# Smaller first pieces of input and weights, and two attention-gate loads moved ahead in the order of TensorE

## The diff under test

The input, before in three pieces of 512, 512 and 1024 KB, comes in four of 256, 256, 512 and 1024 KB; the first two weight units, before in two pieces of 512 KB, come in three of 256, 256 and 512 KB. Each piece is an array of its own in memory, and the pieces of input and weights alternate. The semaphores follow. In the program order of TensorE the first gate load (GA 0) moves ahead of the turning of the queries, and the second (GA 1) ahead of the product with the key weights.

```diff
@@ -107,7 +107,8 @@
 N_LOADS = len(LOADS)
 UNIT_END = [max([u for u, x in enumerate(UNITS) if x[0] <= l] + [-1]) + 1 for l in range(N_LOADS)]
 X_LOADS = [l for l, (name, _) in enumerate(LOADS) if name == "x"]
-X_PIECES = ((0, 2), (2, 2), (4, 4))
+X_PIECES = ((0, 1), (1, 1), (2, 2), (4, 4))
+W_PIECES = ((0, 512), (512, 512), (1024, 1024))
 X_PIECE_OF = [p for p, (_, n) in enumerate(X_PIECES) for _ in range(n)]
 
 
@@ -125,7 +126,7 @@
 W_COUNT = [len([i for i in range(u + 1) if W_SLOT[i] == W_SLOT[u]]) for u in range(len(UNITS))]
 
 
-def build(nc, wts, w_first, w_kv, xp0, xp1, xp2, w_gate, w_small, prm_d, cst_d, gf_d, out):
+def build(nc, wts, w_kv, wp0, wp1, wp2, xp0, xp1, xp2, xp3, w_gate, w_small, prm_d, cst_d, gf_d, out):
     with ExitStack() as ctx:
         def sb(name, shape, dt=F32):
             return ctx.enter_context(nc.sbuf_tensor(name, shape, dt))
@@ -233,7 +234,7 @@
 
         raw_in = [sem(f"raw_in{i}") for i in range(RAW_SLOTS)]
         x_in = [sem(f"x_in{i}") for i in range(len(X_PIECES))]
-        first_in = sem("first_in")
+        first_in = [sem(f"first_in{i}") for i in range(2)]
         last_in = [sem(f"last_in{i}") for i in range(2)]
         first_half, first_ready = sem("first_half"), sem("first_ready")
         prm_in, cst_in, g_in, small_in, gf_in, x_own_ready, stored = (
@@ -411,15 +412,14 @@
                 k, n = X_PIECES[i]
                 l = X_LOADS[k // 4]
                 sync.dma_start(raw_slot(l)[:, 512 * (k % 4):512 * (k % 4 + n)].rearrange("p (k n) -> p k n", k=n),
-                               (xp0, xp1, xp2)[i]).then_inc(x_in[i], 16)
-
-            first = UNITS[0][2]
+                               (xp0, xp1, xp2, xp3)[i]).then_inc(x_in[i], 16)
+
             sync.dma_start(prm[:, :], prm_d).then_inc(prm_in, 16)
-            load_x(0)
-            sync.dma_start(raw_slot(0)[:, 0:first], w_first[0, :, :]).then_inc(first_in, 16)
-            load_x(1)
-            sync.dma_start(raw_slot(0)[:, first:2 * first], w_first[1, :, :]).then_inc(raw_in[0], 16)
-            load_x(2)
+            for i in range(3):
+                load_x(i)
+                at, n = W_PIECES[i]
+                sync.dma_start(raw_slot(0)[:, at:at + n], (wp0, wp1, wp2)[i]).then_inc((*first_in, raw_in[0])[i], 16)
+            load_x(3)
             load(3)
             sync.dma_start(cst[:, :], cst_d).then_inc(cst_in, 16)
             load(4)
@@ -458,7 +458,7 @@
                                         channel_multiplier=1).then_inc(eye_step, 1)
             pool.wait_ge(prm_in, 16)
             for i in range(2):
-                for p in ((0, 1), (2,))[i]:
+                for p in ((0, 1, 2), (3,))[i]:
                     pool.wait_ge(x_in[p], 16)
                 own_x = raw_slot(X_LOADS[i]).rearrange("p (k n) -> p k n", k=4)[:, :, FIRST_OWN:SEQ]
                 nc.gpsimd.tensor_tensor(x_g1[:, 4 * i:4 * i + 4, :], own_x,
@@ -548,7 +548,7 @@
             act.wait_ge(prm_in, 16)
             for i in range(2):
                 x_hi(i)
-                act.wait_ge(first_in, 16)
+                act.wait_ge(first_in[i], 16)
                 cols = slice(512 * i, 512 * i + 512)
                 nc.scalar.activation(w_part(0, 0)[:, cols], unit_raw(0)[:, cols], ACT.Copy).then_inc(
                     (first_half, w_half)[i], 1)
@@ -562,7 +562,7 @@
             act.wait_ge(sp_step, 1)
             nc.scalar.activation(spw[:, 1, :], spw[:, 0, :], ACT.Exp).then_inc(sp_exp, 1)
             for i in range(4):
-                act.wait_ge(x_in[min(i, 2)], 16)
+                act.wait_ge(x_in[(1, 2, 3, 3)[i]], 16)
                 nc.scalar.activation(sq[:, 2 * i:2 * i + 2, :].rearrange("p k n -> p (k n)"),
                                      raw_slot(X_LOADS[i // 2])[:, 1024 * (i % 2):1024 * (i % 2) + 1024],
                                      ACT.Square).then_inc(sq_ready, 1)
@@ -1156,19 +1156,19 @@
                 ins = mm(ps[OWN:P, B_Q, 256:512], qaT[:, k, :], wqs[:, k, :], start=False, stop=k == 1)
             ins.then_inc(q_done, 1)
             lru_gates(5)
+            pe.wait_ge(y_ready, 1)
+            x_rows_by("GA", 0, 512, 4)
             pe.wait_ge(q_tok_ready, 1)
             for j in range(PAIRS):
                 ins = nc.tensor.transpose(ps[:, B_Q, P * j:P * j + P], q_tok[:, P * j:P * j + P], ident)
             ins.then_inc(qT2_done, 1)
-            pe.wait_ge(y_ready, 1)
-            x_rows_by("GA", 0, 512, 4)
+            x_rows_by("GA", 1, 512, 4)
             pe.wait_ge(qbd_ready, 2)
             pe.wait_ge(latT_ready, 1)
             for m in range(PAIRS):
                 ins = mm(ps[:, B_QLAT, P * m:P * m + P], wk[:, m, :], q_bd[:, m, :], start=True, stop=True)
             ins.then_inc(qlat_done, 1)
 
-            x_rows_by("GA", 1, 512, 4)
             lru_gates(6)
             x_rows_by("GA", 2, 512, 4)
             x_rows_by("GA", 3, 512, 4)
@@ -1383,12 +1383,11 @@
     halves = np.arange(P)[None, :] // OWN == np.arange(2)[:, None]
     gf = np.concatenate([halves.astype(np.float32), inp["final_g"].reshape(2, 512)], axis=1)
     xT = inp["x"][0].T.reshape(KD, P, SEQ).transpose(1, 0, 2)
-    w_first = np.ascontiguousarray(wts[0].reshape(P, 2, -1).transpose(1, 0, 2))
-    shared = {"wts": wts, "w_first": w_first, "w_kv": w_kv, "w_gate": w_gate, "w_small": small, "prm": prm, "gf": gf}
+    shared = {"wts": wts, **{f"wp{i}": np.ascontiguousarray(wts[0, :, at:at + n]) for i, (at, n) in enumerate(W_PIECES)}, "w_kv": w_kv, "w_gate": w_gate, "w_small": small, "prm": prm, "gf": gf}
     maps = [dict(shared, **{f"xp{i}": np.ascontiguousarray(xT[:, k:k + n, tokens_of(c)]) for i, (k, n) in enumerate(X_PIECES)},
                  cst=constants(c)) for c in range(CORES)]
     args = [nc.dram_tensor(f"in_{n}", maps[0][n].shape, F32, kind="ExternalInput").ap()
-            for n in ("wts", "w_first", "w_kv", "xp0", "xp1", "xp2", "w_gate", "w_small", "prm", "cst", "gf")]
+            for n in ("wts", "w_kv", "wp0", "wp1", "wp2", "xp0", "xp1", "xp2", "xp3", "w_gate", "w_small", "prm", "cst", "gf")]
     out = nc.dram_tensor("out", (P, 512), F32, kind="ExternalOutput").ap()
     build(nc, *args, out)
     r = _run(nc, [{f"in_{n}": a for n, a in m.items()} for m in maps], core_ids=list(range(CORES)))
```

## The computation

```python
h = rmsnorm(x, norm1_g[l])
proj = h @ w_in[l]          # q_a | kv_a | k_rope | lru_x | lru_y | gate_logits
attn = mla_mixer(q_a, kv_a, k_rope_raw, ...) @ w_o_attn[l]
rec = rglru_bidir(lru_x, conv_w[l], ...)
rec = (jax.nn.gelu(lru_y) * rec) @ w_o_lru[l]
gates = jax.nn.sigmoid(gate_logits)
merged = gates[..., :D_MODEL] * attn + gates[..., D_MODEL:] * rec
x = x + merged @ w_out[l]
h2 = rmsnorm(x, norm2_g[l])
x = x + (jax.nn.silu(h2 @ w_ffn_gate[l]) * (h2 @ w_ffn_up[l])) @ w_ffn_down[l]
return rmsnorm(x, final_g)
```

## Baseline

| | |
|---|---|
| time, median of 2 runs | 211.53 us (210.63 to 212.44) |
| the profiled execution's own time | 211.48 us |
| its span on the slowest core (core 3) | 209.7 us (202.5 to 209.7 over the cores) |
| mean granted TensorE clock, core 3 | 0.840 |
| TensorE busy | 198.9 us, 95% |
| VectorE, ScalarE, GpSimd busy | 78.4, 78.2, 28.0 us |
| moved by DMA | 62.34 MB, 297 GB/s over the span |
| chain that ended last | PE 83%, ACT 6%, DVE 4%, DMA 4% |

### One profiled run, no edit

How to read it: one execution, slowest core, us unless ns; L and a number is a source line. 1 busy time by engine, 2 the same in 40 slices (tenths; PEclk the granted TensorE clock), 3 DMA queues, 4 the chain that set the end, 5 groups by cost and what they waited for, 6 DMA issues and landing times.

```text
span 209.7 us, 2414 instructions; the slowest of 8 cores (202.5 to 209.7 us)
## 1 busy us (share of the span) xinstructions
PE 198.9 (95%) x930; PEld 104.6 (50%) x930; DVE 78.4 (37%) x154; ACT 78.2 (37%) x135; POOL 28.0 (13%) x64
## 2 busy tenths in 40 slices
PE   8599999999999979999999999899999999999991
PEld 8478888995475432232584343233323333476330
DVE  1287747795121998136997130200010101011102
ACT  2368961245985994389622010103010100030001
POOL 6051011364501233001021000010000000000000
PEclk9979888888888876888888888888888888999998
DMA  5999999999999998699899999999999999995001
GB/s 78 308 327 333 337 326 367 334 327 350 344 344 338 347 338 278 205 345 336 247 298 330 344 336 338 333 358 342 333 347 347 344 348 334 359 336 208 0 0 50
DMA packets 9376, 62.34 MB, mean 297 GB/s; under 512 B 1170, under 2 KB 1298, under 8 KB 2324
## 3 DMA queue, kind: packets, MB, share of 16 engines
q1 hardware_dynamic: 9364, 62.19, 88.3%
HBM read 61.92 MB, written 0.26 MB: 297 GB/s over the span
## 4 chain that ended last, share of the span: by engine, by line
PE 83%; ACT 6%; DVE 4%; DMA 4%; issue 1%; SPq 0%; POOL 0%; DVEq 0%; ACTq 0%
PE ps L1246 21%; PE ps L1101 17%; PE ps L1011 12%; PE ps L1267 9%; PE ps L1077 6%; PE ps L1087 5%; DMA raw<-in_w_first 4%; PE ps L1198 2%; PE ps L1188 2%; PE ps L1217 1%; PE ps L1186 1%; PE ps L1113 1%; ACT lru L603 1%; ACT lru L597 1%; DVE st L911 1%
## 5 line engine op out<-in xcount | busy, mean ns | idle before, releaser
L1011 PE MATMUL ps<-x_hl,w_hi 128*128 128x512 f32 x64 | 22.1, 448 | 2.6 <-ACT w_hi L553 2.6
L1246 PE MATMUL ps<-late,mix 128*64 128x512 f32 (+2 forms) x144 | 23.1, 475 | 0.2 <-DVE mix L955 0.2
L1077 PE MATMUL ps<-xc,gw 128*128 128x512 f32 x32 | 18.2, 715 | 0.0
L1011 PEld LDWEIGHTS ps<-x_hl,w_hi 128*128 128x128 f32 x64 | 14.3, 225 | 5.6 <-issue 2.8
L1246 PEld LDWEIGHTS ps<-late,mix 128*64 128x64 f32 x144 | 9.9, 146 | 12.2 <-issue 10.9
L1101 PE MATMUL ps<-late,xg 128*64 128x512 f32 x48 | 13.5, 707 | 0.0
L707 ACT ACTIVATE s_buf<-ps,st 128x512 f32<-128x512 f32 (+1 forms) x3 | 2.0, 654 | 29.4 <-PE ps L1246 29.3
L593 ACT ACTIVATE lru<-ps,hb 128x512 f32<-128x512 f32 x16 | 10.5, 694 | 6.2 <-PE ps L1077 6.2
L1011 PE MATMUL ps<-x_hl,w_lo 128*128 128x512 f32 x32 | 12.4, 424 | 0.0
L1101 PE MATMUL ps<-raw,xg 128*64 128x128 f32 (+2 forms) x80 | 12.4, 473 | 0.0
L597 ACT ACTIVATE lru<-lru,dec 128x512 f32<-128x512 f32 x16 | 12.2, 819 | 0.0
(11 more groups left out here) (207 smaller groups left out, 285.3 us busy)
## 6 DMA issues: line engine op xcount, KB each, us to landing
late<-in_wts SPq DMA_DIRECT2D x22, 1024.0 KB, 18.8
raw<-in_wts SPq DMA_DIRECT2D x18, 1024.0 KB, 19.1
lru<-in_wts SPq DMA_DIRECT2D x6, 1024.0 KB, 15.1
gw<-in_wts SPq DMA_DIRECT2D x2, 1024.0 KB, 15.7
xc<-in_wts SPq DMA_DIRECT2D x2, 1024.0 KB, 17.1
xs<-in_wts SPq DMA_DIRECT2D x2, 1024.0 KB, 19.9
small<-in_w_small SPq DMA_DIRECT2D x1, 1280.0 KB, 24.1
raw<-in_xp SPq DMA_DIRECT2D x2, 512.0 KB, 7.0
```

What stands on the lines that cost most here:

```text
L1011: return mm(ps[:, n, :], unit(u, 2)[w][:, i, P * n:P * n + P], x_hl[:, k, x, :], start=start, stop=stop)
L1077: mm(ps[:, gate_bank(pair, part), :], gw[:, d, part, n, :], xc[:, n, :], start=True, stop=True).then_inc(gate_done, 1)
L1246: ins = mm(ps[OWN * side:OWN * side + OWN, bank, at:at + width], h2T[:, j // 2, j % 2, :], raw_slot(l)[:, col:col + width], start=not j, s ...
```

## On the chip

The kernel now needs 0.89% less time.

| | before | after |
|---|---|---|
| median of the timed executions | 210.66 us (16, 209.58 to 213.58) | 207.90 us (17, 207.28 to 213.70) |
| ratio, with its 95% interval | | 0.9911 (0.9876 to 0.9945) |
| profiled execution, its own time | 211.48 us | 207.90 us |
| its span, slowest core | 209.7 us (core 3) | 206.1 us (core 7) |
| spans of the eight cores | 202.5 to 209.7 us | 204.8 to 206.1 us |

The change makes the kernel 0.9% faster, 1.9 us by the ratio (1.2 to 2.6 by its interval); the forecast was 3.2 us. The medians of all executions differ by 2.8 us.

What follows compares the result with a forecast made beforehand. TensorE was taken to bound the kernel from its first product to the end (95% of the span). Gate loads 2.75 plus start 0.5 made 3.25 us: 211.5 - 3.2 = 208.3 us, range 206.6 to 210.6.

Steps and rivals of the forecast that it cites:

- 2.75 from the gate loads: Around the key-weight product: with the second gate load moved into the q_bd wait, idle and slow load go, 1.56 + 1.19 us.
- The wait of 1.56 us goes: Before the key-weight product: TensorE's idle time waiting for q_bd, 1.56 us, is filled by the second gate load.
- the turning of the queries 2.3 us later: Turned queries come 2.33 us later, at about 74.9, still before ScalarE gets to q_bd at about 75.7.
- The gate load behind it gets back 1.19 us of slow clock: Gate load after the key-weight product: 3.52 us at granted clock 0.51, against 2.33 before it; 1.19 us is regained.
- The start gives at most 0.86 us, counted as 0.5: First stage: first product 2.4 us earlier, but the last 24 wait for residues at 22.13 us; 0.5 us gained.
- The way to the other side: Later third and fourth weight units idle TensorE to 1.2 GHz; ScalarE's q_bd chain swallows gain; about 213 us, no own chance.

## Review

### Why the prediction was right in direction and too large

The forecast was 3.2 us, 208.3 us in the end: 2.75 from the gate loads and 0.5 from the start. Measured were 1.9 us (ratio 0.9911) and 207.9 us, from a kernel before that ran at 210.66 and not at the 211.53 it started from. That the time itself came out 0.4 us from the forecast is in part luck: the starting point was 0.9 us too high and the gain 1.3 us too large. **The main cause is the gate loads: moved into the wait of 1.5 us before the key-weight product, they take that idle time off every core whose clock is held at 0.81, and in all 18 executions of the kernel after on the first chip the slowest core had a mean clock under 0.86.** With the gate loads alone moved, such cores ended 1.7 us earlier on a second chip (206.2 against 207.9) and 1.6 on a third (205.5 against 207.1). On the first chip the two halves were not run apart, but core 6 shows the sum in the traces before and after: it entered the last 24 products of the first stage 0.5 us later (21.75 against 21.28), left the key-weight product and the gate loads 1.0 us earlier (77.43 against 78.41) and ended 1.6 us earlier (205.4 against 207.0); 0.4 us of the rest came at 169 to 178 us, where its 0.81 ended three microseconds earlier.

- *The wait of 1.56 us goes.* Right. In the profile after, gate load, turned queries, gate load and key-weight product follow without a gap from 71.78 to 78.28 us, and the turning of the queries 2.3 us later cost nothing, since ScalarE reaches its copy (at 75.28 us) only behind its own gate work. This holds for the cores at 0.81; on a core at the full clock the wait only shrinks from 2.1 to 1.2 us, and what is gained is lost again in a later wait for a transfer, which grows from 7.3 to 9.7 us on the mean of eight cores and ends at 141.3 us as before (such cores ended at 199.5 against 199.1 us).
- *The gate load behind it gets back 1.19 us of slow clock.* This term was mis-sized. It was read from the slowest core, where the load took 3.52 us at a granted clock of 0.51. On core 6 of the same execution the wait was as long (1.53 us), the clock stayed at 0.81 and the load took 2.3 us; four of eight cores paid. With idle matmuls in the wait no traced core had the half clock, and the median moved by 0.1 us (209.56 against 209.68), that of the held cores by 0.7. With the gate loads alone moved the gain is 1.6 to 1.7 us, not 2.75.
- *The start gives at most 0.86 us, counted as 0.5.* The bound held, the sign of the term did not. It was read from one core, and the bytes behind it were taken to land as before. The first product did move, from 8.0 to 10.0 us over the cores to 6.9 to 7.5; but the residues of the last two weight units were done at 21.0 to 22.5 us, where they had been done at 20.8 to 22.4 (0.3 us later on the mean of the cores), and TensorE waited for them. With the smaller pieces alone the kernel took 212.70 us against 209.68, in four executions from 208.99 to 214.2; with them beside the gate loads, 209.65 against 207.49 for the gate loads alone. In the medians they cost 3.0 and 2.2 us on those two chips, on the cores with a mean clock under 0.86 0.7 and 1.2 us.
- *Why they cost.* Two parts are seen in the traces. Behind the longer wait the clock falls to half on some cores, and the 24 products take 7.87 or 8.86 us where they take 6.56; filling the waits with idle matmuls removed that clock from all cores, and the median fell by 0.7 us (210.14 against 210.82), which is not clear of the scatter. And on cores without it, the full clock stood at 13 to 18 us, where TensorE soon waited for the load, while 0.81 lasted to 178 us and not to 173: 5 x 0.19 = 0.95 us, and 206.5 against 205.5 us of span. This second part is read from traces and not tried by itself, and that the pieces bring it about is not shown: in the same execution of the whole change two cores were at 0.81 from 12 to 171 us and ended at 204.8 and 205.6 us.
- *The way to the other side* was that the pieces let TensorE idle before the last units and drop to 1.2 GHz. The runs showed that mechanism, but smaller: 1.3 to 2.3 us more for the 24 products on two or three of eight cores, and a load that came 0.1 to 0.6 us later on the mean of the cores, not 2. Its other half, that ScalarE's chain behind q_bd swallows the gain of the gate loads, did not come on the cores at 0.81, where no wait for q_bd is left.

What stays open: what decides when a core goes to 0.81. On the first chip the whole change gained 1.9 us, no less than the gate loads alone elsewhere, while on the third chip it took 209.65 and 210.82 us against 209.03 and 209.74 before. In the profile of the first chip all eight cores went to 0.81 at 13 to 14 us and none had a half clock, so neither part of the cost was there. No run changed the time at which 0.81 begins. It may also have a share in the 1.6 us of the gate loads: in the one traced execution of them alone with cores at 0.81 it began at 13 us, in the kernel before on the first chip at 17 us or later, and the kernel before was not traced on the other chips. So the gain of the record is that of the gate loads, and it is not sure on every chip while the pieces stand beside it.

### What to carry to other kernels

Before an earlier start is counted, find the transfer that the end of the stage waits for: if its bytes stay in the queue, the time won at the first product returns as a wait, and a wait can cost more than its length, in clock. Work moved into a wait that the trace names on every core is a sound gain; a slow stretch that stands on some cores only has to be priced over all cores, not from the slowest. Ask too which cores can use the time: here a core at the full clock waits for a transfer later on, and gains nothing. And take the two halves of a change apart: on the cores held at 0.81 one half gave 1.6 to 1.7 us and the other cost 0.7 to 1.2, and in the medians the second cost more than the first gave.

### What the runs showed of the hardware

The granted clock of a core had three levels in these runs, 1.00, 0.81 and 0.50. A core either kept 1.00 for most of the time, and then ended near 199 us, in one set of runs near 196, whatever the order of its work, or went to 0.81 and stayed there long: 19 to 178 us and 17 to 176 in the kernel before, 13 to 173 in the kernel after, with 1.00 before and behind. It can also begin later: two cores of the kernel before were at 0.81 from 49 us nearly to the end, and two from 103 to 202. The Trainium skill, in "TensorE: Matmul & The Clock Gate", Part 1, tells of a peak-current limiter that holds a whole die at 13/16 of the clock, which is 0.8125, for as long as the load lasts. The level agrees with the 0.81 of these rows. The rest differs, and the rows decide: in an execution with the gate loads alone moved, cores 4 and 5 ran at a mean of 0.853 and 0.847 and ended at 205.4 and 205.5 us while cores 6 and 7 of the same die ran at 0.965 and 0.960 and ended at 195.4 and 196.3; and the level was left near 173 us with 30 us of products still to come.

The same wait of 1.5 us brought the clock to half on some cores and not on others of one execution: 0.51 on core 3, 0.81 on core 6 of the kernel before. With idle matmuls in the wait none of eight cores had it.

The smaller pieces also put more cores at 0.81: 36 of 48 with a mean clock under 0.86 for the whole change, against 22 of 64 for the gate loads alone and 18 of 88 for the kernel before beside them; on the second chip 16 of 32 for the pieces alone, against 8 of 48 for the gate loads alone and 10 of 56 for the kernel before. As the slowest of eight cores sets the time, that may count against them too; it was seen, not tried.
